# The state-space stage in another order of work, and the gated layer's first output made at its end, ahead of the barrier

### What does this kernel compute?

```python
xr = einsum('ntgc,gpc->ntgp', ug, bbr)      # and xi: inputs to 64 complex states of 64 groups
_, _, hr, hi = lax.associative_scan(combine, (a_r, a_i, xr, xi), axis=1)
y = einsum('ntgp,gcp->ntgc', hr, c_re) - einsum('ntgp,gcp->ntgc', hi, c_im)
y = gelu(y.reshape(n, t, D_MODEL) + d_skip * uf)
z = y @ w_glu                               # 1024 x 2048
out = z[..., :D_MODEL] * sigmoid(z[..., D_MODEL:])
```

### What was edited?

In the stage's first part the gain product moves from GpSimd to VectorE, and some tables that VectorE reads many times are copied to PSUM. The sums of squares go as 32-row products into four row groups of PSUM with one product behind them, and the table turns stand between them; the norm is made before the sixth table and not before the fourth. Increments are copied in 16 portions through six banks instead of 8 through eight, and GpSimd makes the powers and diagonals before its scaling and its last output table. In the output loop the samples' output is turned ahead of the first `take_u`, VectorE corrects even tiles and GpSimd odd ones, and a tile has one of three slots of PSUM. ScalarE first places a tile as plain float32 (`place`), which frees its slot, and rounds it later in one pass. At the end TensorE makes gate output 0 in the fourth slot, inside the stage, and the gated layer starts with value output 0; the outputs' slots are numbered from 3. Memory addresses that move with this are left out below.

```diff
-FIX_DVE = 4
+FIX_DVE, FIX_POOL = range(0, KT, 2), range(1, KT, 2)
+SLOTS = 3
...
+        self.g_ps = m.ps[:, 5, :].rearrange("p (q c) -> p q c", c=GC)
+        self.z_ps = m.ps[:, 7, 0:2 * NQ].rearrange("p (i q) -> p i q", i=2)
...
-        bank = 2 * (k % 4)
+        bank = 2 * (k % SLOTS)
...
+    def make_w_ps(step, ch, made):
+
+        qs = slice(4 * ch, 4 * ch + 4)
+        x1, x2 = (x.rearrange("p (q t c) -> p q t c", q=4, t=L) for x in (s.wa_ps, s.wb[:]))
+        pv = [bc(s.pww_ps[:, i, :, qs].rearrange("p t q -> p q t"), 3, GC) for i in range(2)]
+        cr, nci = (bc(s.cri[:, i, qs, :], 2, L) for i in range(2))
+        for i, (x, z, op) in enumerate(((cr, nci, ALU.add), (nci, cr, ALU.subtract))):
+            nc.vector.tensor_tensor(x1, pv[0], x, ALU.mult)
+            step(nc.vector.tensor_tensor(x2, pv[1], z, ALU.mult))
+            ins = nc.vector.tensor_tensor(s.w[:, qs, i], x1, x2, op)
...
     @block.gpsimd
     def _(pool):
         step = Chain(pool, f.step_p)
         nc.gpsimd.memset(s.u2[:, G * UC:G * UC + 32], 0.0).then_inc(f.u_zero, 1)
-        pool.wait_ge(f.b_in, 32)
-        for i in range(2):
-            gb = nc.gpsimd.tensor_tensor(s.braw[:, i], s.braw[:, i], s.gb[:], ALU.mult)
-        gb.then_inc(f.gb_made, 1)
-
+        nc.gpsimd.memset(s.bblk[:], 0.0).then_inc(f.b_zero, 1)
         pool.wait_ge(f.pw_made, 1)
...
-        for k in range(FIX_DVE, KT):
+        for n, k in enumerate(FIX_POOL):
             fix(nc.gpsimd.tensor_tensor, step, k, s.pt, s.fix_tmp[:]).then_inc(f.corrected_pool, 1)
-            pool.wait_ge(f.corrected_pool, k - FIX_DVE + 1)
+            pool.wait_ge(f.corrected_pool, n + 1)
...
+            act.wait_ge(f.inc_done, 2 * c + 2)
+            lo, qs = 2 + 2 * (c % 3), slice(2 * c, 2 * c + 2)
+            v = ps[:, lo:lo + 2, 0:2 * (NCH + 1)].rearrange("p q (i n) -> p i q n", i=2)
...
+        def place(k):
 
             act.wait_ge(f.y_turned, k + 1)
             if k == 0:
                 act.wait_ge(f.cols_in, 32)
+            if k >= 2:
+                act.wait_ge(f.blended, k - 1)
             for i, src in enumerate(f.sides(k)):
                 dst = s.ab[:, k % 2, i]
                 dst = dst.rearrange("p (l u) -> p l u", u=2) if i else dst.rearrange("p (g h l) -> p g h l", g=2, h=3)
                 ins = nc.scalar.activation(dst, src, ACT.Copy, scale=s.side[:, i:i + 1])
             ins.then_inc(f.sided, 1)
-            for i, (dst, src) in enumerate(f.pieces(m.xh, k)):
-                if i == 4:
-                    act.wait_ge(f.blended, k + 1)
+            for dst, src in f.pieces(s.xlf[:], k):
                 ins = nc.scalar.activation(dst, src, ACT.Copy)
-            ins.then_inc(f.x_hi, 1)
-
-
-        for k in range(3):
+            ins.then_inc(f.placed, 1)
+
+        def high(k):
+
+            if k in (0, 6):
+                act.wait_ge(f.t_read, 1 + (k > 0))
+            act.wait_ge(f.placed, k + 1)
+            act.wait_ge(f.blended, k + 1)
+            nc.scalar.activation(m.xh[:, k], s.xlf[:, k], ACT.Copy).then_inc(f.x_hi, 1)
+
+
+        gelu(0)
+        gelu(1)
+        place(0)
+        gelu(2)
+        place(1)
+        place(2)
+        for k in range(3, 6):
             gelu(k)
-        act.wait_ge(f.t_read, 1)
-        high(0)
-        high(1)
-        for k in range(3, KT):
-            gelu(k)
-            high(k - 1)
-            if k == 5:
-                ahead.high(act)
-        high(KT - 1)
+            high(k - 3)
+            place(k)
+        gelu(6)
+        high(3)
+        high(4)
+        ahead.high(act)
+        place(6)
+        gelu(7)
+        high(5)
+        high(6)
+        place(7)
+        high(7)
...
+        nc.vector.tensor_tensor(s.z_ps[:, 0], S(2), S(12), ALU.mult)
+        nc.vector.tensor_tensor(s.z_ps[:, 1], S(6), S(12), ALU.mult)
...
-        zr, zi = bc(S(13), 2, GC), bc(S(14), 2, GC)
+        zr, zi = (bc(s.z_ps[:, i], 2, GC) for i in range(2))
...
+        dve.wait_ge(f.g_kept, 1)
+        for i in range(2):
+            ins = nc.vector.tensor_tensor(s.braw[:, i], s.braw[:, i], s.g_ps, ALU.mult)
...
-            if ch == 3:
+            if ch == 5:
...
-        for ch in range(W_DVE):
-            make_w(nc.vector.tensor_tensor, step, ch, s.wa, s.wb, f.w_ready)
+        dve.wait_ge(f.tables, 3)
+        for ch in range(2 * W_DVE):
+            make_w_ps(step, ch, f.w_ready)
...
+            nc.vector.tensor_tensor(m.xl[:, k], s.xlf[:, k], f32(m.xh[:, k]), ALU.subtract).then_inc(f.x_lo, 1)
...
-        for k in range(FIX_DVE):
-            fix(nc.vector.tensor_tensor, step, k, s.pt_ps, s.fix_ps).then_inc(f.corrected, 1)
-            dve.wait_ge(f.corrected, k + 1)
-        for k in range(KT):
+        def correct(n):
+
+            fix(nc.vector.tensor_tensor, step, FIX_DVE[n], s.pt_ps, s.fix_ps).then_inc(f.corrected, 1)
+            dve.wait_ge(f.corrected, n + 1)
+
+        def blend(k):
+
             dve.wait_ge(f.sided, k + 1)
-            nc.vector.tensor_tensor(s.first[:, k % 2], s.ab[:, k % 2, 0], s.ab[:, k % 2, 1], ALU.add).then_inc(f.blended, 1)
+            nc.vector.tensor_tensor(s.xlf[:, k, 0:REST], s.ab[:, k % 2, 0], s.ab[:, k % 2, 1], ALU.add).then_inc(f.blended, 1)
+
+        correct(0)
+        correct(1)
+        blend(0)
+        correct(2)
+        blend(1)
+        blend(2)
+        correct(3)
+        for k in range(3, 6):
+            blend(k)
+            low(k - 3)
+        blend(6)
+        low(3)
+        low(4)
+        ahead.low(dve)
+        blend(7)
+        for k in range(5, KT):
             low(k)
-            if k == 5:
-                ahead.low(dve)
 
...
         def sums(k):
 
             pe.wait_ge(f.squared, k + 1)
-            for j in range(16):
-                mm = nc.tensor.matmul(s.sum_ps, s.blk[:], s.sqx[:, k % 2, j], start=(k == 0 and j == 0), stop=(k == 3 and j == 15))
+            for j in range(4):
+                for x in range(4):
+                    mm = nc.tensor.matmul(s.part_ps[32 * x:32 * x + 32], s.blk[:, 0:32], s.sqx[:, k % 2, 4 * j + x],
+                                          start=(k == 0 and j == 0), stop=(k == 3 and j == 3))
             mm.then_inc(f.summed, 1)
+
+        def norms():
+
+            pe.wait_ge(f.parts_kept, 1)
+            nc.tensor.matmul(s.sum_ps, s.blk[:, 32:160], s.parts[:], start=True, stop=True).then_inc(f.norms, 1)
 
...
-        for k in range(3):
-            sums(k)
+        sums(0)
+        sums(1)
         turn_e(0)
+        sums(2)
+        turn_e(1)
         sums(3)
-        for ch in range(1, 8):
+        turn_e(2)
+        norms()
+        for ch in range(3, 8):
             turn_e(ch)
-        for ch in range(8):
...
-            if k == 3:
-                pe.wait_ge(f.corrected, FIX_DVE)
-            elif k > 3:
-                pe.wait_ge(f.x_lo, k - 3)
+            if k >= SLOTS:
+                pe.wait_ge(f.placed, k - SLOTS + 1)
...
-        pe.wait_ge(f.k_kept, 4)
-        pe.wait_ge(f.local, 1)
-        for k in range(3):
-            take_u(k)
...
         mm.then_inc(f.ys_turned, 1)
+        pe.wait_ge(f.k_kept, 4)
+        pe.wait_ge(f.local, 1)
+        for k in range(3):
+            take_u(k)
...
-            if k < FIX_DVE:
-                pe.wait_ge(f.corrected, k + 1)
+            if k in FIX_DVE:
+                pe.wait_ge(f.corrected, FIX_DVE.index(k) + 1)
             else:
-                pe.wait_ge(f.corrected_pool, k - FIX_DVE + 1)
...
         f.turn_y(pe, 0)
         take_states(2)
         f.turn_y(pe, 1)
+        take_u(3)
         f.turn_y(pe, 2)
-        take_u(3)
         for k in range(3, KT):
             take_states(k)
             if k < KT - 1:
                 take_u(k + 1)
             f.turn_y(pe, k)
+        ahead.gate(pe, m)
...
-        self.n_slot = 0
+        self.n_slot = 3
...
+    def gate(self, pe, m):
+
+        bank = Outs().bank[0]
+        pe.wait_ge(self.s.w_lo, 1)
+        for k in range(KT):
+            pe.wait_ge(self.scan.x_lo, k + 1)
+            wh, wl = (w[:, 0, 256 * k:256 * k + 128] for w in (self.s.wh, self.s.wl))
+            for i in range(2):
+                out, c = m.ps[:, bank + i, 0:HALF], slice(HALF * i, HALF * i + HALF)
+                self.nc.tensor.matmul(out, wh, m.xh[:, k, c], start=(k == 0), stop=False)
+                self.nc.tensor.matmul(out, wh, m.xl[:, k, c], start=False, stop=False)
+            for i in range(2):
+                out, c = m.ps[:, bank + i, 0:HALF], slice(HALF * i, HALF * i + HALF)
+                ins = self.nc.tensor.matmul(out, wl, m.xh[:, k, c], start=False, stop=(k == KT - 1))
+        ins.then_inc(self.s.done, 1)
...
         for j in range(N_GLU):
             pe.wait_ge(s.w_lo, w_.done("tile", j))
             for i, name in enumerate(("gate", "value")):
+                if (j, i) == (0, 0):
+                    continue
                 product(o_.at[name, j], j, lambda k: 256 * k + 128 * i, m.xh, m.xl, KT, COLS)
```

(86 more changed lines are left out.)

59 lines of the change are left out of this document (30 added, 29 removed).

### What did one profiled run look like?

The page is one execution under the profiler, slowest core; times in us unless marked ns, Lnnn a source line. Parts: engine busy times, 40 slices in busy tenths (PEclk is TensorE's granted clock), DMA queues, the critical chain, the costliest instruction groups (busy, mean ns, idle before and its releaser), DMA issues.

```text
span 1159.5 us, 20021 instructions; the slowest of 8 cores (1131.2 to 1159.5 us)
## 1 busy us (share of the span) xinstructions
PE 1031.6 (89%) x8310; PEld 993.7 (86%) x8310; DVE 823.6 (71%) x1174; ACT 478.8 (41%) x690; POOL 389.2 (34%) x309
## 2 busy tenths in 40 slices
PE   4694698999877989999999999899989999899996
PEld 4684588999877989898989898899987887899996
DVE  8888743235679896979787889675346565689775
ACT  4270153223543445353535353554202233466653
POOL 5596820002468455554647362152100000000000
PEclk9885687899989999999999999999997999999998
DMA  6007113122121222121222222311493220587740
GB/s 202 1 17 176 43 37 115 69 74 74 37 73 37 73 74 75 71 102 49 106 73 73 73 74 73 132 49 62 144 310 146 81 103 38 184 291 251 255 146 24
DMA packets 19673, 118.44 MB, mean 102 GB/s; under 512 B 3040, under 2 KB 4960, under 8 KB 6528
## 3 DMA queue, kind: packets, MB, share of 16 engines
q1 hardware_dynamic: 17328, 109.60, 27.7%
q0 software_dynamic: 1104, 6.52, 1.7%
q10 hardware_dynamic: 1152, 1.05, 0.5%
HBM read 114.48 MB, written 2.68 MB: 101 GB/s over the span
## 4 chain that ended last, share of the span: by engine, by line
PE 55%; DVE 14%; issue 8%; DMA 4%; ACT 2%; POOL 2%; DVEq 0%; POOLq 0%; ACTq 0%
PE PS L2670 9%; PE PS L2375 5%; PE PS L2378 5%; PE PS L2376 5%; PE PS L2671 4%; PE PS L2425 4%; DVE WL L1919 3%; PE PS L2426 3%; PE PS L2427 3%; DVE H L1996 3%; DMA SMASK<-c_smask 3%; PE PS L2545 3%; DVE BOP L1980 2%; PE PS L2587 2%; PE PS L2627 2%
## 5 line engine op out<-in xcount | busy, mean ns | idle before, releaser
L2425 PE MATMUL PS<-XBH,WH 128*128 128x322 f32 x448 | 141.7, 316 | 13.1 <-DVE HR L1976 7.8
L2407 PE MATMUL PS<-BOP,WH 128*128 128x322 f32 x392 | 127.0, 324 | 29.1 <-DVE H L1996 24.0
L2426 PE MATMUL PS<-XBL,WH 128*128 128x322 f32 x448 | 140.7, 314 | 0.0
L2427 PE MATMUL PS<-XBH,WL 128*128 128x322 f32 x448 | 140.4, 313 | 0.0
L2409 PE MATMUL PS<-BOP,WL 128*128 128x322 f32 x392 | 124.9, 319 | 0.0
L2408 PE MATMUL PS<-BOP,WH 128*128 128x322 f32 x392 | 124.7, 318 | 0.0
L2407 PEld LDWEIGHTS PS<-BOP,WH 128*128 128x128 f32 x392 | 76.8, 196 | 35.3 <-issue 35.3
L1919 DVE TENSOR_TENSOR WL<-RAW,WH 128x1024 fp32r<-128x1024 f32 x60 | 96.7, 1615 | 7.8 <-ACT WH L1608 7.8
L2425 PEld LDWEIGHTS PS<-XBH,WH 128*128 128x128 f32 x448 | 85.9, 192 | 14.8 <-DVE WL L1919 8.8
L2375 PE MATMUL PS<-XH,WH 128*128 128x322 f32 x288 | 90.7, 321 | 3.4 <-PEq L2720 3.4
L2376 PE MATMUL PS<-XL,WH 128*128 128x322 f32 x288 | 90.6, 320 | 0.0
(11 more groups left out here) (425 smaller groups left out, 2843.4 us busy)
## 6 DMA issues: line engine op xcount, KB each, us to landing
RAW<-w_split SPq DMA_DIRECT2D x46, 1024.0 KB, 4.9
RAW<-w_whole SPq DMA_DIRECT2D x26, 1024.0 KB, 6.7
RING<-w_whole SPq DMA_DIRECT2D x22, 1024.0 KB, 5.8
U<-x_turned SPq DMA_DIRECT2D x4, 1040.0 KB, 13.5
H<-x_cols SPq DMA_DIRECT2D x1, 2576.0 KB, 10.8
MASK<-c_mask POOLq DMA_DIRECT2D x1, 1728.0 KB, 16.2
KC<-cache_k POOLq DMA_DIRECT2D x1, 1152.0 KB, 22.0
VCACHE<-cache_v POOLq DMA_DIRECT2D x1, 1152.0 KB, 27.6
```

Of the source, the lines that this page charges most:

```text
L2407: mm(out, wh[:, at], bh[:, k], start=(k == 0 and p not in ONTO[DOWN]), stop=False, skip_group_check=True)
L2425: mm(out, wh[:, at], bh[:, k], start=(k == 0 and p not in ONTO[UP]), stop=False, skip_group_check=True)
L2426: mm(out, wh[:, at], bl[:, k], start=False, stop=False, skip_group_check=True)
L2427: ins = mm(out, wl[:, at], bh[:, k], start=False, stop=(k == KT // 2 - 1), skip_group_check=True)
```

### What were the times without the change?

| | us |
|---|---|
| median of 3 runs | 1157.43 (1152.64 to 1162.81) |
| the profiled execution | 1161.64 |
| span of its slowest core | 1159.5 (others 1131.2 to 1152.4) |
| TensorE busy | 1031.6 (89%) |
| VectorE busy | 823.6 (71%) |
| ScalarE busy | 478.8 (41%) |
| GpSimd busy | 389.2 (34%) |

### Faster or slower?

Faster: a run takes 1.3% less time than it did.

| | before | changed |
|---|---|---|
| median of 5 runs, us | 1157.43 (1151.05 to 1172.91) | 1141.08 (1138.48 to 1142.11) |
| ratio | | 0.9867, 95% interval 0.9818 to 0.9917 |
| span of the profiled core, us | 1159.5 (core 6) | 1140.3 (core 3) |

The ratio compares the fast runs of both kernels (means 1156.0 and 1140.7 us); the run before of 1172.91 us is a slow one and is left out.

A forecast was written before the change was run, and what follows sets the result against it. VectorE was taken to carry the chain early in the stage and TensorE to bound the program behind it. Gains of 7 + 7 + 6 = 20 us took 1157.4 to 1137 us, range 1124 to 1149.

The forecast's parts named there:

- 7 us in the early part of the stage: State-space stage ahead of the carries: faster PSUM operands, cheaper sums and GpSimd's new order were to return 7 us.
- 7 in its output loop: Output loop: samples turned first and corrections shared alternately by VectorE and GpSimd were to return 7 us in all.
- 6 at the hand-over to the layers: Hand-over to the gated layer: 8.3 us leave the layer, 2 us are lost in the stage, net 6 us.
- Two products that took 2.68 us each: Early stage, VectorE: with the broadcast operand in PSUM about 1.2 us each, 3 us back; the gain product costs 1.3.
- The wait for the turned tables: Early stage: VectorE's 5.2 us wait behind the sums of squares on TensorE was to shrink through cheaper sums.
- The samples' wait: Output loop: VectorE's 4.3 us wait for the samples' output, to be cut by turning the samples first.
- TensorE's wait for corrections, 7.4 us: Output loop: TensorE's 7.4 us wait, to be cut by corrections shared alternately by VectorE and GpSimd.
- The rival: Output loop: three PSUM slots cost some 3 us on each of eight tiles, near 1165 us; slower by over 1%: 0.04.
- seven eighths of the first output: Hand-over: this share of the first output's 48 products was to run while the last tile is placed and split.

### Why was the prediction right, and where its terms were not?

**The time.** 1137 us was forecast, with 1124 to 1149 as the range, and 1141.1 was measured, ratio 0.9867 (0.9818 to 0.9917). The forecast added up 7 us in the early part of the stage, 7 in its output loop and 6 at the hand-over to the layers, 20 us in all. The cores' median reaches the first product of the MLP, behind both, 14.4 us earlier: 7.4 us are gained by the carried states, 11.5 by the last transposes of the loop and 14.4 there. That the whole time came within 4.1 us of the forecast is luck in part, as the last paragraph shows.

**The main cause.** The gain comes from the chain of the state-space stage, and most of it from two waits. First, carried states are ready 7.4 us earlier (110.8 for 118.2 us). Input matrices made with PSUM operands give 3.5 us of it: put back as before, and nothing else, they cost that much at this point. The other 3.9 us are left without them. There the wait of the carry, in which VectorE joins the segments, for GpSimd's share of the scan is gone: 3.6 us in the profiled core and 5.2 to 5.3 in six others, since GpSimd's scan ends at 81 instead of 107 us. GpSimd's old order was not put back alone, so this second share is read from the traces and not from a run of its own. Second, the output loop (first product with states to last transposes) takes 34.3 instead of 42.5 us on cores at the full clock; on core 5 TensorE was idle for 7.6 us of it before and is for 1.6 us now. Sharing the corrections alternately is 4.9 us of the gain: with VectorE correcting tiles 0 to 3 in a row again the loop took 39.2 us (on one core TensorE waits 3.3 us there, and its granted clock is 0.83 for the 10 us around it, an estimated 1.7 us more) and the kernel stood at 0.9932 of the time before. Tying the fourth tile's inputs to those corrections as well took it to 41.3 us.

**The early part, 7 us, held as a sum but not as it was made up.** Two products that took 2.68 us each were expected at about 1.2 and took 0.68. The wait for the turned tables was to shrink, and grew from 5.2 to 6.2 us, so only two thirds of the matrices' gain passed on. And the new order put GpSimd's long products beside VectorE's smallest instructions: a copy of 32 elements took 2.03 us, for 0.17 alone. With GpSimd's last table held back until these were done, and nothing else changed, the scan started 3.8 us earlier; the kernel ran at 0.9857 of the time before, which is too near 0.9867 to tell apart. The Trainium skill, "SBUF — State Buffer", section "Who interferes with whom", puts such delays down to one pair of ports that VectorE and GpSimd share. A VectorE instruction with two inputs in SBUF contends there with one of GpSimd's that reads SBUF, and so does a copy when it runs in a mode that uses both of VectorE's ports; whoever issues first has the pair for its whole instruction. Outside those modes, an instruction with at most one input in SBUF keeps clear. The traces agree: products with one operand in PSUM take 0.68 us beside GpSimd's, one with both in SBUF 2.51, and the copy of 32 elements ended with GpSimd's product. That this copy ran in such a mode, no trace shows.

**The samples' wait did not come back.** The forecast counted on 7 us from two waits in the output loop, and the first was VectorE's 4.3 us for the samples' output. It was read off the slowest core, where alone it was that long; on the other seven it was 0 to 1.7 us before, and on the eight cores it is 0 to 4.2 us after. The way from the carried states to the first states product became longer, 9.6 us for 7.4 in the medians. The input products now stand behind the samples' turn, and TensorE pauses in that turn for 2.6 to 5.0 us that no data explains (before, 2.0 to 3.8 us, with the input products already made). With the 2.6 MB load of the columns started behind the turn, and nothing else changed, the pause was 1.3 to 1.8 us, the way 7.6 us and the ratio 0.9848 (0.9820 to 0.9876). That the pause is a fetch of instructions is the likeliest reading, not shown. The Trainium skill, "Advanced Engine Details and Errata", section "ISA Cache", has instructions cached in lines of 16 KB, 256 instructions each; no run here shows this or what fills them.

**TensorE's wait for corrections, 7.4 us, was not what it seemed.** This is the other wait that the 7 us were made of. Most of it stood ahead of the loop, as the slowest core before shows at its first product with states:

```profile
129.43 3.79 PE L957 MATMUL PS<-W,XS 64*128 64x128 f32 x32 [6.12 <-DVE XS L436]
```

This product has to wait until tile 0 is corrected, 6.8 us after the copy of the carried states at the earliest, in both kernels. Moving the input products behind the samples' turn fills such time and doesn't shorten the way: the 6.1 to 7.5 us of waiting there are gone on all cores, and the way grew. Inside the loop the waits for corrections were only 1.3 to 4.3 us. What the loop gave back all the same, 8.2 us at the full clock, is these, the wait until an older tile was split (0.9 to 1.9 us), and clock: the granted clock in core 5 was 0.97 over the loop and is 1.00, and the same products were busy for 35.2 us and are for 33.0. From the carried states to the last transposes the cores' median nevertheless fell by 3.7 us only, 49.8 to 46.1, for the forecast's 7: the longer way to the first states product and two cores at clock 0.81 took the rest. Without either it is 41.7 to 42.0 us on three cores, some 8 us less than before.

**The rival did not show.** Three PSUM slots in place of four were to make TensorE wait some 3 us for the placing of an older tile, on each of eight tiles. In the loop of the change TensorE waits for no placing; on core 5 its one wait is 1.6 us for the gelu of the last tile.

**The hand-over, 6 us, was oversized.** The step that failed is that seven eighths of the first output would run while the last tile is placed and split. TensorE is busy with the loop until 153.5 us in core 5 and starts the output at 154.66, after 1.2 us of waiting for the weights' low part; its 48 products then take 7.4 us without a gap. What it could fill was only the idle time around the barrier, 3.4 to 3.6 us before, of which 1.2 us in front of the output and 0.7 at the barrier are left. What comes on top is the clock: before, the layers began after that idle time and their first products started 0.27 us apart, at a granted clock of 0.50, which is 1.2 GHz; now TensorE works up to the barrier, and on the cores at the full clock (1.00, 2.4 GHz) they start 0.15 us apart. With the output put back behind the barrier, and nothing else, the idle time there was 4.2 us and this stretch took 3.4 to 4.2 us longer; the ratio was 0.9917 (0.9887 to 0.9947).

**From the stage to the end.** In the two profiled executions the cores' median keeps 9.9 of the 14.4 us at the last product. Between the two points it took 842.0 us before and 845.9 after, and 845 to 848 us with the six edits of the changed kernel, none of which touches that part. But 842.0 is one execution, with 833 to 852 us on its cores, and no run tried whether the shorter stage costs time later. The mean granted clock of the cores is 0.959 to 0.960 in the median over the runs before and 0.956 after. Over all runs the middle core took 1142.8 and 1144.2 us before (13 and 7 later runs) and 1130.0 after, 13 to 14 us less, which is near the stage's 14.4. The metric's 16.3 us are more. In those later runs the kernel before had a median of 1153.8 and 1152.3 us instead of 1157.4, and against them 1141.1 is a gain of 11 to 13 us. So part of the 16.3 us that came so near the forecast's 20 is how the five runs before happened to fall.

### What carries over to other kernels?

Work moved ahead of a barrier is worth the idle time it fills there and the clock it keeps up, not its own length: check that the engine is idle where the work is put, and that the work's operands are there. A wait read off the slowest core is worth looking up on the others before it enters a sum. So is where in the chain it stands: a wait ahead of a product that something else holds back is filled by moved work, and not shortened. Beside GpSimd's product of 2.06 us VectorE's copy of 32 elements cost 2.03 us, so a new order of one of these engines has to be laid beside the small steps of the other.

### What did the runs show of the hardware?

TensorE's granted clock had a level between the two of 1.2 and 2.4 GHz: cores 0 and 1 of the changed kernel ran the loop at 0.81 while core 5 had 1.00 (windows of 30 us, core 0 first; the columns are the length and the busy us of TensorE's products, its weight loads, VectorE, ScalarE and GpSimd, each with its count, then granted clock, DMA share and GB/s).

```profile
120.00:150.00 30.00, 30.00 (x308) 28.32 (x308) 17.15 (x31) 14.96 (x45) 23.39 (x24) 0.81 0.11 32
```

```profile
120.00:150.00 30.00, 30.00 (x368) 28.29 (x368) 19.05 (x31) 20.14 (x56) 25.14 (x25) 1.00 0.05 14
```

Both were busy throughout, and 308 products passed instead of 368; the loop took 40.1 instead of 34.3 us. That is more than the 4.9 us of the alternate corrections, and no edit chose it: the kernel before had 0.81 there on two other cores, and the traces of the six edited kernels had none. Short dips are another thing: with the corrections in blocks, TensorE waited 3.3 us for them, and the granted clock of the 10 us around it was 0.83. A pause of TensorE between two products of one unbroken series, without any operand to wait for, was 2.6 to 5.0 us while another queue loaded 2.6 MB, and 1.3 to 1.8 us with that load started later. Beside a product of GpSimd's, VectorE's product of 128x512 elements took 2.51 us with both operands in SBUF and 0.68 us with one of them in PSUM.
